# Streaming encoder trunk: modulation vector summed per 512-column piece instead of accumulated over a third

## What was changed

A slab now holds all rows of w_mod for 512 columns, a twelfth of one layer's vector. The four column groups of TensorE take a quarter of the rows each, so that the bank holds four partial sums of the same columns. Each of the 24 slabs is copied on its own by ScalarE, four products with pick32 (one where the partition is s, 32 + s, 64 + s or 96 + s) turn it and add the four parts, and VectorE adds the bias to 4 x 9 elements. Banks 5 and 6 take the place of banks 0 to 2. The slabs come in the same order and size, at the same steps.

```diff
--- before.py
+++ after.py
@@ -106,7 +106,6 @@
     return norm_of(n), 0, P * out_count(n // 2) if n % 2 else NG[n // 2 % 2]
 
 
-MOD_PAIRS, MOD_THIRDS = KT // 2, 3 * DEPTH
 MOD_AT = {**{c: c for c in range(4)}, **{BASE[0]["X"] + c: 4 + c for c in range(8)}, **{BASE[0]["Z"] + c: 12 + c for c in range(12)}}
 
 
@@ -228,7 +227,7 @@
        "mg": 16, "m1": 8, "m2": 8, "merged": 8, "x_new": 8,
        "tail_t": 7, "tail_c": 7,
        "q_taken": 16, "late": 8, "qturn": 1, "scores": 8, "p0": 1, "q_ex_in": 4, "q_ex_out": 4,
-       "mod_main": 1, "mod_row": 1, "mod_turned": 1, "mod_add": 1}
+       "mod_main": 1, "mod_row": 1, "mod_sum": 1, "mod_add": 1}
 CONSTS = 14
 WRITTEN = DEPTH * 192
 
@@ -497,7 +496,9 @@
 
         cin = room(0, KT, 9)
 
-        mod_row = room(RM - 512, 512)
+        def mod_row(c):
+
+            return room(RM - 512, 512)
 
         mod_slab = ring[:].rearrange("p n c -> p (n c)").rearrange("p (s c) -> p s c", s=4)
         fin_sq, fin_rs, fin_y = room(0, KT, P), room(1024, P), room(2048, D)
@@ -713,28 +714,24 @@
 
                 def modulation(c):
 
-                    third, pair = divmod(c, MOD_PAIRS)
-                    if pair == 0 and third >= 2:
-                        pe.wait_ge(S["mod_row"], third - 1)
+                    if c == 12:
+                        pe.wait_ge(S["state"], at("state", 0, 3))
+                    if c:
+                        pe.wait_ge(S["mod_row"], c)
                     pe.wait_ge(mod_in[c % 4], 16 * (c // 4 + 1))
                     for kk in range(2):
-                        k = 2 * pair + kk
                         for q in range(4):
-                            w = mod_slab[:, c % 4, (4 * kk + q) * 512:(4 * kk + q + 1) * 512]
-                            last = pe.matmul(bank(third % 2)[32 * q:32 * q + 32, :], cT[:, k, :], w, start=k == 0, stop=k == KT - 1,
-                                             skip_group_check=True)
+                            w = mod_slab[:, c % 4, (2 * q + kk) * 512:(2 * q + kk + 1) * 512]
+                            last = pe.matmul(bank(5)[32 * q:32 * q + 32, :], cT[:, 2 * q + kk, :], w, start=kk == 0, stop=kk == 1)
                     last.then_inc(S["mod_main"], 1)
 
-                def modulation_turn(c):
-                    third, pair = divmod(c, MOD_PAIRS)
-                    if pair < MOD_PAIRS - 1:
-                        return
-                    pe.wait_ge(S["mod_row"], third + 1)
-                    if third:
-                        pe.wait_ge(S["mod_add"], third)
+                def modulation_sum(c):
+                    pe.wait_ge(S["mod_row"], c + 1)
+                    if c:
+                        pe.wait_ge(S["mod_add"], c)
                     for d in range(4):
-                        last = pe.transpose(bank(2)[:, d * P:(d + 1) * P], mod_row[:, d * P:(d + 1) * P], ident[:])
-                    last.then_inc(S["mod_turned"], 1)
+                        last = pe.matmul(bank(6)[:, d * 9:d * 9 + 9], mod_row(c)[:, d * P:(d + 1) * P], pick32[:, 0:9], start=True, stop=True)
+                    last.then_inc(S["mod_sum"], 1)
 
                 def steps_of_dt(lay, first, last, k):
 
@@ -818,9 +815,12 @@
                         front(r, u)
                     if i == 1:
                         pe.wait_ge(S["mdta"], tt + 1)
-                        if u == 0 and r:
+                        if u == 0 and r == 0:
+                            pe.wait_ge(S["mod_row"], 12)
+                            pe.wait_ge(S["mod_add"], 12)
+                        elif u == 0:
                             pe.wait_ge(S["p0"], chosen(r))
-                        elif u:
+                        else:
                             pe.wait_ge(S["state"], at("state", l, t))
                             pe.wait_ge(S["e"], at("e", tt - 1, 3))
                         for hh in range(2):
@@ -947,6 +947,9 @@
                             pe.wait_ge(S["sadded"], at("sadded", l, 7))
                         else:
                             pe.wait_ge(S["state"], at("state", l, 3))
+                            if r == 0:
+                                pe.wait_ge(S["mod_row"], 24)
+                                pe.wait_ge(S["mod_add"], 24)
                         for q in range(2):
                             last = pe.matmul(bank(5 + q)[:, 0:lay.N], wslot[:, (n + 1) % SLOTS, q * P:(q + 1) * P], lay.lx[:, i, :],
                                              start=True, stop=True)
@@ -1008,7 +1011,6 @@
                         pe.wait_ge(S["mg"], at("mg", r, 15))
                         pe.wait_ge(S["m2"], at("m2", r, 7))
                         if r == 0:
-                            pe.wait_ge(S["mod_add"], MOD_THIRDS)
                             for k in range(KT):
                                 last = rows_of(k, 0, 0, bank(5, 2)[:, k * P:(k + 1) * P])
                             last.then_inc(S["qturn"], 1)
@@ -1069,7 +1071,7 @@
                     norm(2 * r, i, N1_SQ)
                     x_stage(r, i - b["X"])
                     if r == 0 and i - 2 in MOD_AT:
-                        modulation_turn(MOD_AT[i - 2])
+                        modulation_sum(MOD_AT[i - 2])
                     if r == 0 and i in MOD_AT:
                         modulation(MOD_AT[i])
                     ssd_stage(r, i - b["S"])
@@ -1183,13 +1185,12 @@
                                            bias=modE[:, l, shift * KT + k, 0:1]).then_inc(S["modulated"], 1)
 
                 def modulation(c):
-                    third, pair = divmod(c, MOD_PAIRS)
-                    if pair < MOD_PAIRS - 1:
-                        return
                     act.wait_ge(S["mod_main"], c + 1)
-                    if third:
-                        act.wait_ge(S["mod_turned"], third)
-                    act.activation(mod_row, bank(third % 2), ACT.Copy).then_inc(S["mod_row"], 1)
+                    if c:
+                        act.wait_ge(S["mod_sum"], c)
+                    if c == 12:
+                        act.wait_ge(S["state"], at("state", 0, 3))
+                    act.activation(mod_row(c), bank(5), ACT.Copy).then_inc(S["mod_row"], 1)
 
                 def fill(r, j, xpad, acc):
 
@@ -1366,7 +1367,7 @@
                         q //= 2
                         act.wait_ge(projected, POS[r, "M"] + 4 * j + 2 * q + 1)
                         if r == 0 and i == 1:
-                            act.wait_ge(S["mod_turned"], MOD_THIRDS)
+                            act.wait_ge(S["mod_sum"], 24)
                         if j:
                             act.wait_ge(*((S["m2"], at("m2", r, j - 1)) if q else (S["m1"], at("m1", r, j - 1))))
                         act.activation(lay.gates[:, q, :], bank(3 + 2 * q)[:, 0:lay.N], ACT.Tanh, scale=0.5).then_inc(S["mg"], 1)
@@ -1592,24 +1593,20 @@
                         dve.tensor_tensor(v, v, b16(modE[:, l, shift * KT:(shift + 1) * KT, 1:9]), ALU.add).then_inc(S["sampled"], 1)
 
                 def modulation(c):
-                    third, pair = divmod(c, MOD_PAIRS)
-                    if pair < MOD_PAIRS - 1:
-                        return
-                    l, i = divmod(third, 3)
-                    dve.wait_ge(S["mod_turned"], third + 1)
-                    m = modE[:, l, 16 * i:16 * i + 16, :].rearrange("p (q d) s -> p q d s", q=4)
-                    dve.tensor_tensor(m, bank(2).rearrange("p (d q s) -> p q d s", d=4, q=4)[:, :, :, 0:9],
-                                      b16(vec[:, l, BMOD + 16 * i:BMOD + 16 * i + 16].rearrange("p (q d) -> p q d", q=4), 9),
+                    l, i = divmod(c, 12)
+                    dve.wait_ge(S["mod_sum"], c + 1)
+                    m = modE[:, l, 4 * i:4 * i + 4, :]
+                    dve.tensor_tensor(m, bank(6)[:, 0:36].rearrange("p (d s) -> p d s", s=9), b16(vec[:, l, BMOD + 4 * i:BMOD + 4 * i + 4], 9),
                                       ALU.add).then_inc(S["mod_add"], 1)
-                    dve.wait_ge(S["mod_add"], third + 1)
-                    part = (1, 2, 4)[i]
-                    v = modE[:, l, part * KT:(part + 1) * KT, :]
-                    if i == 1:
+                    dve.wait_ge(S["mod_add"], c + 1)
+                    if i in (3, 9):
+                        v = modE[:, l, 4 * i - 4:4 * i + 4, :]
+                        ln = LN1 if i == 3 else LN2
+                        dve.scalar_tensor_tensor(v, v, 1.0, b16(vec[:, l, ln:ln + KT], 9), ALU.add, ALU.mult).then_inc(S["modset"], 1)
+                    if i == 5:
+                        v = modE[:, l, 4 * i - 4:4 * i + 4, :]
                         dve.tensor_scalar(v, v, 0.5, None, ALU.mult).then_inc(S["modset"], 1)
-                    else:
-                        ln = LN2 if i else LN1
-                        dve.scalar_tensor_tensor(v, v, 1.0, b16(vec[:, l, ln:ln + KT], 9), ALU.add, ALU.mult).then_inc(S["modset"], 1)
-                    dve.wait_ge(S["modset"], third + 1)
```

(3 more changed lines are left out.)

## What the kernel has to compute

```python
def layer(x, c, ...):
    mod = (jax.nn.silu(c) @ w_mod + b_mod)[:, None, :]        # c: 9 x 1024, w_mod: 1024 x 6144
    sh1, sc1, g1, sh2, sc2, g2 = jnp.split(mod, 6, axis=-1)
    h = rmsnorm(x, ln1_w) * (1.0 + sc1) + sh1
    tm, ssd_h, ssd_b, lru_h, lru_b = token_mixer(h, ...)      # projections, SSD scan, RG-LRU, merge, output projection
    x = x + g1 * tm
    h = rmsnorm(x, ln2_w) * (1.0 + sc2) + sh2
    x = x + g2 * peer(h, peer_wq, peer_k1, peer_k2, peer_u, peer_v)   # 128 gathered experts for each token
    return x, ssd_h, ssd_b, lru_h, lru_b
```

## Baseline

| | |
|---|---|
| median of 3 runs | 4407.29 us (4406.82 to 4416.98) |
| profiled execution | 4416.98 us, span 4415.1 us |
| mean granted TensorE clock | 0.808 of full speed |
| TensorE, weight loads | busy 3164.7 us (72%), 1851.2 us (42%) |
| VectorE, ScalarE, GpSimd | busy 2826.0 us (64%), 1493.4 us (34%), 1458.7 us (33%) |
| DMA | 1610.92 MB, mean 365 GB/s |

### Profiler output for the unedited kernel

The page is one execution under the profiler, slowest core; times in us unless marked ns, Lnnn a source line. Parts: engine busy times, 40 slices in busy tenths (PEclk is TensorE's granted clock), DMA queues, the critical chain, the costliest instruction groups (busy, mean ns, idle before and its releaser), DMA issues.

```text
span 4415.1 us, 61675 instructions
## 1 busy us (share of the span) xinstructions
PE 3164.7 (72%) x22548; PEld 1851.2 (42%) x22548; DVE 2826.0 (64%) x6583; ACT 1493.4 (34%) x4701; POOL 1458.7 (33%) x1298
## 2 busy tenths in 40 slices
PE   7999947879987544689888748879987444444443
PEld 3458824555544212345465525655544222121111
DVE  3431378874458887686744788774469875585554
ACT  2142134364232223454722336363232222232222
POOL 0000042223433444354333334224333344443342
PEclk9999968889998756799999878889998655565555
DMA  9334498989999899999999999989999999999997
GB/s 372 149 137 141 128 383 344 337 324 386 406 400 369 353 421 418 375 400 416 417 417 418 401 373 404 362 336 401 419 410 346 359 421 419 421 420 420 421 421 329
DMA packets 285242, 1610.92 MB, mean 365 GB/s; under 512 B 61786, under 2 KB 66704, under 8 KB 117900
## 3 DMA queue, kind: packets, MB, share of 16 engines
q0 software_dynamic: 184320, 1342.26, 74.4%
q1 hardware_dynamic: 80656, 256.81, 15.5%
q10 hardware_dynamic: 19964, 7.91, 0.7%
HBM read 1597.63 MB, written 7.91 MB: 364 GB/s over the span
## 4 chain that ended last, share of the span: by engine, by line
DMA 26%; PE 24%; DVE 21%; ACT 6%; issue 4%; POOL 2%; ACTq 0%; SPq 0%; DVEq 0%; POOLq 0%
DMA ring<-in_peer_uv,units 25%; PE psum L684 15%; DVE ring L2013 9%; PE psum L1096 5%; POOL ring L671 2%; DVE both L1871 1%; ACT diag L1475 1%; PE psum L1118 1%; DVE best L1877 1%; DVE best L1870 1%; DVE both L1918 1%; DVE partf L1920 1%; DVE both L1914 1%; DVE places L1870 1%; DVE places L1877 1%
## 5 line engine op out<-in xcount | busy, mean ns | idle before, releaser
L671 POOL DMA_INDIRECT ring<-in_peer_uv,units x1280 | 1455.5, 1137 | 2920.3 <-PE psum L1096 2150.8
L2013 DVE SCALAR_TENSOR_TENSOR ring<-ring,hrow 128x1024 f32<-128x1024 f32 x1280 | 1539.1, 1223 | 876.5 <-DMA ring<-in_peer_uv,units 819.4
L1096 PE MATMUL psum<-ring,diag 128*32 128x256 f32 x10240 | 921.1, 491 | 995.5 <-ACT diag L1475 995.4
L684 PE MATMUL psum<-hT,wslot 128*128 128x384 f32 (+1 forms) x4192 | 1241.5, 452 | 14.4 <-DVE region L1768 6.2
L684 PEld LDWEIGHTS psum<-hT,wslot 128*128 128x128 f32 x4192 | 813.5, 198 | 421.2 <-issue 88.7
L1096 PEld LDWEIGHTS psum<-ring,diag 128*32 128x32 f32 x10240 | 327.7, 131 | 1521.0 <-ACT diag L1475 1180.7
L1465 ACT ACTIVATE gel<-hid 128x2 f32<-128x2 f32 x640 | 129.1, 202 | 1759.7 <-DVE ring L2013 1750.3
L684 PE MATMUL psum<-region,wslot 128*128 128x256 f32 (+1 forms) x1536 | 439.8, 440 | 4.7 <-ACT region L1359 3.6
L684 PEld LDWEIGHTS psum<-region,wslot 128*128 128x128 f32 x1536 | 288.8, 192 | 139.9 <-issue 26.0
L1475 ACT ACTIVATE diag<-pick,wgt 128x32 f32<-128x32 f32 x1280 | 331.7, 306 | 0.0
L1469 ACT ACTIVATE wgt<-gel,units 128x1 f32<-128x1 f32 x1280 | 307.3, 287 | 21.0
(11 more groups left out here) (258 smaller groups left out, 2789.7 us busy)
## 6 DMA issues: line engine op xcount, KB each, us to landing
wslot<-in_w_tiles SPq DMA_DIRECT2D x360, 512.0 KB
ring<-in_w_modt SPq DMA_DIRECT2D x24, 2048.0 KB, 9.6
ring<-in_peer_uv,units POOLq DMA_INDIRECT x1280, 14.5
wslot<-in_w_gate SPq DMA_DIRECT2D x32, 128.0 KB
region<-in_states_t SPq DMA_DIRECT2D x16, 256.0 KB, 13.2
region<-in_states_n SPq DMA_DIRECT2D x16, 256.0 KB, 10.5
out_new_ssd_sample<-region ACTq DMA_DIRECT2D x16, 256.0 KB, 19.7
xT<-in_x_t SPq DMA_DIRECT2D x1, 2560.0 KB, 9.1
```

Of the source, the lines that this page charges most:

```text
L671: pool.indirect_dma_start(ring[:, n, :], None, table, bass.IndirectOffsetOnAxis(ap=units[:, s % 2, block, 0, quad:quad + 1].bitcast(U32), ...
L684: last = pe.matmul(out, wslot[:, n % SLOTS, k * P:(k + 1) * P], src(k), start=k == 0, stop=k == KT - 1)
L1096: last = pe.matmul(psum[c * BLOCK:(c + 1) * BLOCK, block % 2, block // 2 * 256:(block // 2 + 1) * 256], diag[:, n, :], ring[:, n, D + c * ...
L2013: dve.scalar_tensor_tensor(out=ring[:, n, 0:D], in0=ring[:, n, 0:D], scalar=1.0, in1=hrow[:, e % 2, :], op0=ALU.mult, op1=ALU.mult, accum_ ...
```

## On the chip

Change in run time: +0.9%.

The changed kernel takes 4447.2 us in the median of four runs (4440.67 to 4456.84), the kernel before, run beside it, 4412.14 us. The ratio is 1.009, with a 95% interval of 1.0073 to 1.0106, that is 32 to 47 us slower, 40 us by the ratio itself, or about 4452 us. Over all 18 runs of the changed kernel on record the median is 4450.3 us (4440.67 to 4466.06), so the four runs read a little low. The profiled execution took 4456.84 us (span 4455.0 us), the slowest of the four, so its span overstates the median.

A forecast was written before the change was run, and what follows sets the result against it. The prediction took TensorE to bound the kernel where the change acts; -2 + 17 + 14 + 2 gave +31 us, less DMA waits swallowed by longer steps 29 us, so 4436 us, between 4424 and 4450.

The forecast's parts named there:

- transposes removed: Six turns of four transposes, 0.6 us each, go, five of them outside the start; about 2 us saved on the path.
- sums outside the waits: On TensorE, 24 sums of four products are added at 0.9 us each; 19 fall outside waits and cost 17 us.
- copies behind sums: One row buffer makes main products wait for a copy behind a sum: 0.85 us, 6 times in X, 10 in Z and LX; 14 us.
- wait for the state addition: Once, the products at 173.87 us must wait for the state addition that ends at 175.78 us: 2 us.
- start, and DMA waits swallowed by longer steps: Weights' DMA sets the start's pace, its waits hide the first four sums; longer steps swallow DMA waits, taking +31 to 29 us.
- TensorE bounds the stage: During the Z and LX projections TensorE has no idle time; its loss moves first gather and end nearly one for one.
- The forecast's other side: Sums and copies hide behind neighbouring projections, smaller VectorE additions shorten the start: 4404 us; chance of a faster kernel 0.02.

## Afterwards

### Why the prediction was right on the chain and too low at the start

Main cause. The kernel became slower by a ratio of 1.009 (interval 1.0073 to 1.0106), about 40 us, because each of 24 pieces of the modulation vector now needs a sum of its own on TensorE and a copy of its own on ScalarE, where four pieces used to accumulate in PSUM, and TensorE is the engine that sets the pace there. Two parts of about equal size make most of the cost: 0.81 us of TensorE for each sum (15.4 us for 19 sums), and a chain through ScalarE, in which the next products wait for a copy that had to wait for the sum right ahead of them (0.80 us in each of 16 steps, 12.8 us). The same late copies hold back the first norm by 3 us and one sum behind Z by 1.9 us. With two row buffers the wait went and the kernel took 4428.8 us (ratio 1.0032) against 4447.2 us (ratio 1.009); with one product in each sum, which leaves modulation values out and keeps all waits and copies, it took 4431.0 us (1.0045); with both, 4418.6 us (1.0012), against 4412 us before.

The forecast was 4436 us, 29 us slower, between 4424 and 4450 us. The four runs' median, 4447.2 us, lies inside; 4452 us, the ratio times the time before, and the median of all 18 runs, 4450.3 us, lie just above.

Forecast and measured, at the first gather (559.25 us before, 596.82 us after, so 37.6 us later):

| term | forecast | measured |
|---|---|---|
| transposes removed | -2 | -1.8 (0.44 us in each of four steps) |
| sums outside the waits | +17 (19 x 0.9) | +15.4 (19 x 0.81) |
| copies behind sums | +14 (16 x 0.85) | +12.8 (16 x 0.80) |
| wait for the state addition | +2 | +1.9 |
| start, and DMA waits swallowed by longer steps | -2 | +3.3 |
| TensorE waits for VectorE's small additions | 0 | +2.4 (0.47 and 1.92) |
| lower granted clock | 0 | about 3 |
| sum | 29 | about 37 of 37.6 |

The forecast named 1 us more for the start as possible, but did not add it.

- That TensorE bounds the stage and its loss passes to the end one for one: right. The first gather came 37.6 us later, the span ended 39.9 us later, and in all six profiles the time from the first gather to the end stayed between 3850.6 and 3858.2 us.
- That a sum costs 0.9 us: nearly right, from products of 16 columns 0.23 us apart. A step with a sum and no wait grew by 0.81 us, 0.20 us for each product. The Trainium skill, page "TensorE: Matmul & The Clock Gate", section "LDWEIGHTS (loading the stationary operand)", puts the time of a load, in ns, at its number of columns divided by 1.2. An estimate from it for the 8 loads of 128 columns in a sum is 853 ns. As the time that a sum adds to the step the trace agrees within 5% (0.81 us); the record of a single such load is longer than that rule gives (0.19 us against an estimate of 0.11 us), and there the record counts.
- That the row buffer closes a chain through ScalarE in 16 steps: right, count and price (0.75 us idle and 0.80 us in the step). The same gap came back in step after step on the engine that should be full. The Trainium skill, page "Perfetto Trace Analysis", names this sign in "Optimization Strategy": a repeating gap can mean that there isn't space for the next tile. Here a second buffer took every one of these gaps away, but so did the order alone: with the sums one step earlier and a single buffer the kernel took 4427.7 us.
- The step that failed is the start: that the DMA of the weights sets its pace, so that the first sums and copies fall into DMA waits and the longer steps win 2 us by swallowing such waits. It looked at TensorE alone. But the copy of the fourth piece moved from 32.49 to 35.68 us, because it waited for the third sum, and behind that copy ScalarE has the table load and the square root of the first norm. The reciprocal went from 35.17 to 38.24 us and the first projection from 47.54 to 50.88 us. DMA waits did shrink, from 18.1 to 15.7 us, but ahead of this chain, where nothing was won. The term came out at +3.3 us and not -2, 5 us off. With two row buffers, or with the sums one step earlier, the reciprocal was back at 35.23 and 35.34 us, so the chain is shown to cost 3 us here; the other 0.4 us are products at a lower clock.
- Left out: the additions of VectorE. They were counted only as smaller work. Each sum now also waits for the addition before it, and VectorE does its additions behind its other work. Where that work was long, a softplus in one X step, a reciprocal of 2.55 us and a convolution behind Z, TensorE waited 0.47 and 1.92 us. With two row buffers, and with the sums one step earlier, the long wait was gone and 0.1 us of the short one was left. The long one is the chain again: the reciprocal itself was late behind a copy that waited for a sum.
- Left out as well: about 3 us of lower granted clock. It isn't shown to come from the change; it may be luck.
- The forecast's other side, sums and copies hidden behind neighbouring projections (4404 us), did not happen: each of the 16 steps grew by 1.61 us. It needed a TensorE with idle time, and between the Z projections of the kernel before there was none.
- The sum hides opposite errors: the sums and the copies were put 2.8 us too high, the start, VectorE's waits and the clock about 11 us too low.

### What to carry to other kernels

Before splitting an accumulation into pieces, count for each piece what leaves the accumulator: the copy, the turning product with its weight loads, the addition, and every wait between them, on the engine that sets the pace of that stage. For a buffer with one place, write down in which order the engines reach producer, reader and next producer; if the reader stands right ahead of the next product on the pacing engine, the copy's whole latency is paid in every step, and moving the reader one step earlier can be as good as a second buffer. Then look at what else stands behind the new waits in the order of the other engines, as the table load and the square root did here.

### What the runs showed of the hardware

- A product with a 128x128 float32 stationary tile and 9 columns costs TensorE 0.20 us when four follow each other at full clock, though its records read 0.26 us each for the two halves: records overlap, and the step's growth (0.81 us for four) is the figure to use. With one such product of 36 columns instead of the four, the step was 0.16 us longer than before the change.
- A signal from TensorE to ScalarE, a copy of 0.60 us and the signal back held TensorE 0.75 us in each of the 16 steps of two kernels: the signals add only 0.15 us to the copy.
- Equal work after an equal wait differed by 1.0 us in 6.4 with the granted clock (5.41 and 6.43 us after 3.6 us of waiting), so one such difference between two profiles isn't to be put down to a change.
